# A two-layer hybrid decoder trunk on eight cores: half of the first chunk's copies on GpSimd's queue, norm squares added on GpSimd, merge gates three units ahead of their products

**Trace summary.** The page is one execution under the profiler, slowest core; times in us unless marked ns, Lnnn a source line. Parts: engine busy times, 40 slices in busy tenths (PEclk is TensorE's granted clock), DMA queues, the critical chain, the costliest instruction groups (busy, mean ns, idle before and its releaser), DMA issues.

```text
span 2232.4 us, 39811 instructions; the slowest of 8 cores (2221.3 to 2232.4 us)
## 1 busy us (share of the span) xinstructions
PE 2101.2 (94%) x13440; PEld 1020.0 (46%) x13440; DVE 1267.6 (57%) x2360; ACT 899.3 (40%) x1775; POOL 392.0 (18%) x529
## 2 busy tenths in 40 slices
PE   5998999999998999998998899999989979999997
PEld 2343444444443444444554445555545534455553
DVE  3545477723635487734653648785156455588823
ACT  3235255512235255532335425553133362365511
POOL 1000024410000024410000003442000000044410
PEclk9998999999998999999999999999999989999998
DMA  7743434434643444455885334333377533333334
GB/s 148 179 100 64 76 66 82 78 69 98 164 101 57 76 76 76 74 144 99 205 194 125 69 59 76 58 59 76 70 152 161 126 57 58 57 58 64 67 72 98
DMA packets 81318, 211.44 MB, mean 95 GB/s; under 512 B 16256, under 2 KB 31360, under 8 KB 80768
## 3 DMA queue, kind: packets, MB, share of 16 engines
q0 software_dynamic: 38880, 133.71, 34.0%
q1 hardware_dynamic: 36352, 64.03, 11.0%
q10 hardware_dynamic: 5888, 11.16, 1.7%
HBM read 284.79 MB, written 16.78 MB: 135 GB/s over the span
## 4 chain that ended last, share of the span: by engine, by line
PE 83%; DVE 5%; ACT 4%; issue 4%; DMA 2%; ACTq 1%; DVEq 0%; SPq 0%; POOL 0%; POOLq 0%
PE bank L600 30%; PE bank L429 29%; PE bank L647 14%; PE bank L500 6%; PE bank L460 2%; PE bank L418 2%; ACT sg L720 1%; DMA shift<-aext 1%; ACTq L676 1%; DVE wsum L1189 1%; PE bank L514 1%; DVE sg L1212 1%; DVE f L1189 1%; ACT sq L689 1%; ACT L833 1%
## 5 line engine op out<-in xcount | busy, mean ns | idle before, releaser
L600 PE MATMUL bank<-h,wslot 128*128 128x512 bf16 x2816 | 616.1, 379 | 3.9 <-DVE x L1231 2.7
L429 PE MATMUL bank<-h,wslot 128*128 128x510 bf16 (+1 forms) x2992 | 602.6, 355 | 17.0 <-DVE aext L1026 7.9
L600 PEld LDWEIGHTS bank<-h,wslot 128*128 128x128 bf16 x2816 | 271.3, 98 | 327.1 <-issue 5.8
L429 PEld LDWEIGHTS bank<-h,wslot 128*128 128x128 bf16 x2992 | 274.6, 99 | 319.0 <-issue 52.7
L1255 DVE SCALAR_TENSOR_TENSOR accg<-bank,fw,accg 128x510 f32<-128x510 f32 (+1 forms) x440 | 293.7, 667 | 102.1 <-ACT accg L901 102.0
L647 PE MATMUL bank<-act,wslot 128*128 128x510 bf16 (+1 forms) x1760 | 336.8, 348 | 0.0
L1340 POOL TENSOR_TENSOR act<-acc,gl 128x510 bf16<-128x510 f32 (+1 forms) x220 | 246.1, 1119 | 397.7 <-ACT gl L883 350.2
L1255 DVE SCALAR_TENSOR_TENSOR acc<-bank,fw,acc 128x510 f32<-128x510 f32 (+1 forms) x440 | 292.6, 665 | 11.8 <-ACT acc L901 11.4
L720 ACT ACTIVATE sg<-bank 128x510 f32<-128x510 f32 (+1 forms) x240 | 126.0, 532 | 315.7 <-PE bank L429 211.6
L689 ACT ACTIVATE sq<-x 128x510 bf16<-128x510 f32 (+1 forms) x184 | 99.8, 560 | 361.9 <-DVE x L1277 259.4
L647 PEld LDWEIGHTS bank<-act,wslot 128*128 128x128 bf16 x1760 | 160.7, 98 | 159.7
(11 more groups left out here) (93 smaller groups left out, 1590.0 us busy)
## 6 DMA issues: line engine op xcount, KB each, us to landing
wslot<-w_up POOLq DMA_DIRECT2D x88, 512.0 KB, 6.4
wslot<-w_in POOLq DMA_DIRECT2D x80, 512.0 KB, 7.1
shift<-aext SPq DMA_DIRECT2D x240, 105.1 KB, 3.1
wslot<-w_down POOLq DMA_DIRECT2D x32, 512.0 KB, 6.4
shift<-aext SPq DMA_DIRECT2D x240, 65.6 KB, 2.8
wslot<-w_conv_out POOLq DMA_DIRECT2D x16, 512.0 KB, 7.4
wslot<-w_out POOLq DMA_DIRECT2D x16, 512.0 KB, 7.2
wslot<-w_down POOLq DMA_DIRECT2D x16, 384.0 KB, 8.9
```

Source lines behind the costliest of these rows:

```text
L429: ins = nc.tensor.matmul(K.bank[b][:, 0:t.n], lhsT=w[:, kc, 128 * cc:128 * (cc + 1)], rhs=src[:, kc, t.lo:t.lo + t.n], start=(kc == 0), st ...
L600: return nc.tensor.matmul(K.bank[b][:, 0:2 + t.n if one else 10 * NWIN], lhsT=w[:, kc, 128 * cc:128 * (cc + 1)], rhs=rhs, start=(kc == 0), ...
```

**Timings so far.**

- time, median of 3 (lowest to highest): 2235.05 us (2234.34 to 2354.9)
- profiled execution: time, span: 2233.48 us, 2232.4 us
- cores, shortest to longest: 2221.3 to 2232.4 us
- mean granted TensorE clock of the cores: 0.978 to 0.982
- PE busy: 2101.2 us (94%), 13440 matmuls
- DVE, ACT, POOL busy: 1267.6 us (57%), 899.3 us (40%), 392.0 us (18%)
- chain that ended last, by engine: PE 83%, DVE 5%, ACT 4%, issue 4%, DMA 2%
- L418, the norms' matmuls: 200, 68.5 us busy, 33.7 us of idle time before them
- L1340, GpSimd's products of the ConvFFN: 220, 1119 ns each

**Computes.**

```python
def rmsnorm(x, g): return x * rsqrt(mean(x * x, -1) + EPS) * g

def layer(x, ...):                      # D = 1024, 2F = 5632, two layers, then a final rmsnorm
    h = rmsnorm(x, norm1_g)
    z = h @ w_in                        # D -> 5D: za, zg, zp, gate_a, gate_b
    a = za * sigmoid(zg)
    a = causal_dwconv(a, prev_conv, conv_dw)           # width 31
    a = silu(layernorm(a + conv_b)) @ w_conv_out
    p = multiscale_pool(zp) @ w_pool * pool_scale      # windows 2, 4, 8, 16
    m = sigmoid(gate_a) * a + sigmoid(gate_b) * p
    x = x + m @ w_out
    up = causal_dwconv(rmsnorm(x, norm2_g) @ w_up, prev_ffn, ffn_dw)   # width 3
    v, g = split(up)
    return x + (gelu(g) * v) @ w_down
```

**Change tried.** It has four parts. (1) For tiles 0 and 1 of every norm but the first layer's first, GpSimd adds up the squares of chunks 0 to 5 (`NADD = 6`) in a float32 buffer and writes the sum into the bfloat16 buffer of chunk 5's square; TensorE then makes three matmuls in place of eight. The additions stand between GpSimd's weight loads. (2) Groups 2 and 3 of chunk 0's shifted copies are issued by GpSimd ahead of the third `za` load, no longer by ScalarE. (3) In the merge `ga` of unit u is made ahead of `wco` of unit u - 3. (4) The final norm of the first group's last tile moves into the second group's beginning, and in the last layer the final norm of tile 1 is summed and applied earlier.

```diff
+NADD = 6
+def added(kind, G, l, t):
+    return t.idx < 2 and not (kind == "n1" and l == 0)
 def norm_sum(kind, G, l, c, t):
     i = (kind, G.idx, l, t.idx, c)
+    first = NADD - 1 if added(kind, G, l, t) else 0
+    if c < first:
+        return
...
-    pe.wait_ge(S["sq"], i)
+    if added(kind, G, l, t) and c == NADD - 1:
+        pe.wait_ge(S["na"], i)
+    else:
+        pe.wait_ge(S["sq"], i)
     nc.tensor.matmul(..., start=(c == first), stop=(c == NCH - 1))
@@ TensorE, merge
-            for u, (d, t) in enumerate(merge_units(G), len(mix_units(G))):
-                ...
-                b = take(("ga",) + i)
-                dense(b, wg, d % 2, K.h, t, "ga", i)
-                freed[b] = (S["sgc"], i)
-                b = take(("wco",) + i)
-                pe.wait_ge(S["cso"], (g, l, t.idx, NCH - 1))
-                dense(b, wc, d % 2, K.cs, t, "wco", i)
-                freed[b] = (S["gam"], i)
+            merge = merge_units(G)
+            for u in range(len(merge) + 3):
+                if u < len(merge):
+                    d, t = merge[u]
+                    ...
+                    b = take(("ga",) + i)
+                    dense(b, wg, d % 2, K.h, t, "ga", i)
+                    freed[b] = (S["sgc"], i)
+                if u >= 3:
+                    d, t = merge[u - 3]
+                    ...
+                    b = take(("wco",) + i)
+                    pe.wait_ge(S["cso"], (g, l, t.idx, NCH - 1))
+                    dense(b, wc, d % 2, K.cs, t, "wco", i)
+                    freed[b] = (S["gam"], i)
@@ TensorE, w_out and w_down
-                while len(pend) > (0 if t.idx < 2 else 3):
+                while len(pend) > (3 if t.idx > 1 else pend[0][3] == NADD - 1 if pend else 0):
                     norm_sum(*pend.pop(0))
...
-                    while kc == 8 and pend and t.idx < 2:
+                    while kc in (8, 16) and pend and t.idx < 2 and (kc == 16 or pend[0][3] != NADD - 1):
+                        norm_sum(*pend.pop(0))
+                    while kc == 8 and pend and (kind, t.idx, d) == ("fin", 2, 5):
                         norm_sum(*pend.pop(0))
@@ ScalarE
-            act.wait_ge(S["fha"], (g, l, 0))
-            ...
-            act.wait_ge(S["glu"], (g, l, 0, G.end))
-            shifted(nc.scalar, S["rina"], (g, l), K, G, 0, (2, 3))
@@ VectorE
+                if l == 0 and g > 0 and t.idx < 2:
+                    norm_part("fin", GROUPS[g - 1], 0, GROUPS[g - 1].tiles[-1], range(4 * t.idx, 4 * t.idx + 4))
                 gated(1, t)
...
-                elif kind == "fin" and G.last and t.idx == 2 and d in (5, 7):
-                    norm_part(kind, G, nl, G.tiles[1], range(2 * d - 10, 2 * d - 6))
+                elif kind == "fin" and G.last and t.idx == 2 and d > 4:
+                    norm_part(kind, G, nl, G.tiles[1], {5: (0, 1, 2, 3), 6: (4, 5), 7: (6, 7)}[d])
...
-            if kind == "fin":
+            if kind == "fin" and G.last:
                 norm(kind, G, nl, G.tiles[-1])
@@ GpSimd
+    def add_squares(count):
+        for _ in range(min(count, len(adds))):
+            kind, G, l, c, t = adds.pop(0)
+            ...
+            if last_add:
+                pool.wait_ge(*last_add.pop())
+            pool.wait_ge(S["sq"], i)
+            if c == 0:
+                P_.tensor_copy(out=acc, in_=sq).then_inc(S["na"].hit(i), 1)
+            else:
+                P_.tensor_tensor(out=sq if c == NADD - 1 else acc, in0=acc, in1=sq, op=ALU.add).then_inc(S["na"].hit(i), 1)
+            last_add.append((S["na"], i))
...
         gate_before(i)
+        if (kind, q) == ("uv", 1):
+            adds += [("n2", G, l, c, t) for c, t in by_tile(G) if t.idx < 2 and c < NADD]
+            add_squares(NADD + 2 if G.end == 1 else 2 * NADD)
+        elif (kind, q) in (("ug", 1), ("uv", 2)):
+            add_squares(2)
+        elif kind == "dn" and tag[4] == 0 and q > 1:
+            if q == 2:
+                nk, nl = ("n1", l + 1) if l + 1 < DEPTH else ("fin", 0)
+                adds += [(nk, G, nl, c, t) for c, t in down_units(G, l) if t.idx < 2 and c < NADD]
+            add_squares(2 * (q - 1))
+        elif kind == "za" and q < 2:
+            add_squares(5 - 4 * q)
+        if (kind, q) == ("za", 2):
+            ...
+            pool.wait_ge(S["glu"], (g, l, 0, GROUPS[g].end))
+            shifted(nc.gpsimd, S["rina"], (g, l), K, GROUPS[g], 0, (2, 3))
...
         load_weight(i)
```

More of the change, by code:

```diff
@@ L98 @@
         "sq sd sga cs zx sgb sgc lsq lm2 lln lsd av ag gl "
-        "rs hn fha fsa sha glu fhz fsz shz lvar lna lu lu2 cso et ps pb pm gat xo mask dcv vt1 vt gt1 gt hw hh am xd yf gam").split()
+        "rs hn fha fsa sha glu fhz fsz shz lvar lna lu lu2 cso et ps pb pm gat xo mask dcv vt1 vt gt1 gt hw hh am xd yf gam na").split()
 class P:
@@ L192, in __init__ @@
         self.lnB = sb("lnB", [128, MAXT], F32)
-        self.lnrest = sb("lnrest", [128, 4 * awid - 4 * MAXT])
+        self.nacc = [sb(f"nacc{i}", [128, TW], F32) for i in range(2)]
         with ExitStack() as six:
@@ L414, in norm_sum @@
             b = 6 + t.idx % 2
-            if c == 0 and b in freed:
+            if c == first and b in freed:
                 pe.wait_ge(*freed[b])
-        pe.wait_ge(S["sq"], i)
+        if added(kind, G, l, t) and c == NADD - 1:
+            pe.wait_ge(S["na"], i)
+        else:
+            pe.wait_ge(S["sq"], i)
         nc.tensor.matmul(K.bank[b][:, 0:t.n], lhsT=K.onesD[:, :], rhs=K.sq[sq_slot(K, i)][:, 0:t.n],
-                         start=(c == 0), stop=(c == NCH - 1)).then_inc(S["zsq"].hit(i), 1)
+                         start=(c == first), stop=(c == NCH - 1)).then_inc(S["zsq"].hit(i), 1)
         freed[b] = (S["sd"], (kind, G.idx, l, t.idx))
@@ L561, in pe_program @@
                             ln_sum(c, t2)
-            for u, (d, t) in enumerate(merge_units(G), len(mix_units(G))):
-                i = (g, l, d, t.idx)
-                wg, wc = weight("ga", g, l, d // 2), weight("wco", g, l, d // 2)
-                b = take(("ga",) + i)
-                dense(b, wg, d % 2, K.h, t, "ga", i)
-                freed[b] = (S["sgc"], i)
-                b = take(("wco",) + i)
-                pe.wait_ge(S["cso"], (g, l, t.idx, NCH - 1))
-                dense(b, wc, d % 2, K.cs, t, "wco", i)
-                freed[b] = (S["gam"], i)
+            merge = merge_units(G)
+            for u in range(len(merge) + 3):
+                if u < len(merge):
+                    d, t = merge[u]
+                    i = (g, l, d, t.idx)
+                    wg = weight("ga", g, l, d // 2)
+                    b = take(("ga",) + i)
[3 more added lines that the diff above has]
+                    d, t = merge[u - 3]
+                    i = (g, l, d, t.idx)
+                    wc = weight("wco", g, l, d // 2)
+                    b = take(("wco",) + i)
+                    pe.wait_ge(S["cso"], (g, l, t.idx, NCH - 1))
+                    dense(b, wc, d % 2, K.cs, t, "wco", i)
+                    freed[b] = (S["gam"], i)
                 for t2 in G.tiles[1:]:
                     for c in range(NCH):
-                        if u == square_hook(G, t2, c) + 1:
+                        if u + len(mix_units(G)) == square_hook(G, t2, c) + 1:
                             ln_sum(c, t2)
@@ L682, in act_program, with square @@
     sqs, sgs, accs, accgs, gls, rss = [], [], [], [], [], []
-    def square(key, src, n, sig):
+    def square(key, src, n, sig, early=False):
         i = len(sqs)
@@ L689, in square @@
         nc.scalar.activation(out=K.sq[i % 3][:, 0:n], in_=src, func=AF.Square).then_inc(S[sig].hit(key[1:] if sig == "lsq" else key), 1)
-        sqs.append((S["ls"], key[1:]) if sig == "lsq" else (S["zsq"], key))
+        sqs.append((S["ls"], key[1:]) if sig == "lsq" else (S["na" if early else "zsq"], key))
     def square_x(kind, G, l, c, t):
-        square((kind, G.idx, l, t.idx, c), K.x[:, c, t.lo:t.lo + t.n], t.n, "sq")
+        square((kind, G.idx, l, t.idx, c), K.x[:, c, t.lo:t.lo + t.n], t.n, "sq", added(kind, G, l, t) and c < NADD - 1)
     def root(kind, G, l, t):
@@ L781, in act_program @@
                         pooled(p, t)
-            act.wait_ge(S["fha"], (g, l, 0))
-            if G.has_s:
-                act.wait_ge(S["fsa"], (g, l, 0))
-            act.wait_ge(S["glu"], (g, l, 0, G.end))
-            shifted(nc.scalar, S["rina"], (g, l), K, G, 0, (2, 3))
             for t in second_tiles(G, l):
@@ L1341, in gate @@
                          in1=K.gl[K.bk.get(("gl",) + i, 0)][:, 0:t.n], op=ALU.mult).then_inc(S["am"].hit(i), 1)
+    adds, last_add = [], []
+    def add_squares(count):
+        for _ in range(min(count, len(adds))):
+            kind, G, l, c, t = adds.pop(0)
+            i = (kind, G.idx, l, t.idx, c)
+            sq, acc = K.sq[sq_slot(K, i)][:, 0:t.n], K.nacc[t.idx][:, 0:t.n]
+            if last_add:
[6 more added lines that the diff above has]
+            last_add.append((S["na"], i))
     def gate_before(i):
```

(9 more changed lines are left out.)

**Estimate beforehand.** TensorE, busy 94% of the span, was taken to bound the kernel. The terms gave 2235 - 17 - 8 - 3 + 44 = 2251 us, taken as 2246 us, range 2205 to 2266 us.

**Outcome.** New time over old: 1.017, so slower.

The changed kernel takes 2272.0 us (median of four, lowest 2271.0), the kernel before 2234.7 us beside it: ratio 1.017, 95% interval 1.015 to 1.019. It is slower by 37 us; the forecast was 2246 us in a range of 2205 to 2266. In some executions of every kernel the cores of one die show a lower granted clock and take longer (2375.7 us here); the ratios leave these out, and so does a time called undisturbed, which is given where it differs from the median of all.

What follows compares the result with a forecast made beforehand.

Steps and rivals of the forecast that it cites:

- The bound: Whole kernel: TensorE, busy 94% of the span, sets the time, which moves only where its stream shortens or waits differently.
- The gains: Down product's norm matmuls, 17 us; ScalarE's copies ahead of the second chunk's gates, 8 us; final norms at the tail, 3 us.
- The copies' part: Second chunk's gates: ScalarE no longer issues eight copies ahead of them, so the 7.9 us wait on aext should go.
- The 80 norm matmuls that went: Between the down product's runs of 22 matmuls: five of eight norm matmuls go, 0.21 us each, about 17 us.
- The tail: End of the kernel: the earlier final norms give perhaps 3 us.
- The additions might hold back weight loads: GpSimd's order: additions could delay the weight loads it also issues, ending at some 2290 us; slower had chance 0.06.
- The mechanism of the merge: Merge: six banks, three holding unread gates; third product and seventh gate wait, about 7 us per first-group layer, 15 per second-group layer.
- the merge's +44 us: Merge in all layers of both groups: the new order loses 44 us together, already net of the stalls filled.
- The last step: From the sum of 2251 us to 2246 us, since TensorE may slip less than worked out; range top 2266 us.

**Why the prediction was right in direction and wrong in size.**

The changed kernel took 2272.0 us where 2246 us was forecast, outside the range of 2205 to 2266. The main cause of the outcome is the merge's new order, which makes each gate three units ahead of its product. With that order alone put back the kernel took 2206.3 us, 65.7 us less; with that order alone in the kernel of before it took 2305.4 us, 71 us more. Everything else in the change gains 28 us. The step of the forecast that failed is the price of this order: +44 us, with every matmul behind a stall counted at full clock, where it measured +66; a further 5 us were taken off the sum without a row for it.

**The bound.** That TensorE sets the time was right: it is busy 92% of the span after, and every gain and loss was found in its stream.

**The gains, forecast as 17 + 8 + 3 = 28 us.** Measured 28 us together (2234.4 to 2206.3 with the merge's order put back). The copies' part, forecast 8 us, came out at about 5 us (2210.9 with ScalarE issuing them again as well, against 2206.3): the wait for `aext` at the gates, 7.9 us before, is nearly gone, but one of 3.9 us stands at the convolution in its place. The 80 norm matmuls that went, forecast as 17 us, are 17.0 us of TensorE's busy time (2101.2 to 2084.2 us with the merge's order put back). The tail, from the last down matmul to the end, shrank by 6.7 us where 3 us was forecast. The last two are read from the traces and were not run by themselves.

**The additions might hold back weight loads.** The forecast named this as the way to 2290 us. It did not happen: the 96 operations of the sums took 106.7 us of GpSimd's time, and the `w_up` stretches took 671.4 us against 671.2. TensorE waited for a sum in five places, 3.3 us together, and its waits for ScalarE's squares at the same norm matmuls fell from 31.6 to 26.1 us.

**The mechanism of the merge was right.** The forecast said that three gates waiting in six banks, and a ScalarE that reads each only behind the LayerNorm step of the unit before, would stall the third product and the seventh gate in the first group, and three to four units in a row in the second. In the first group's second layer the trace shows 4.0 us at the third product and 6.1 us at the seventh gate, and besides them 3.7 us at the third gate, where the old order had its 4.9 us stall for the LayerNorm (forecast to be filled in part), and 2.7 us at the sixth; over the span TensorE's wait for the gates is 67.2 us against 6.8. Letting ScalarE read a gate ahead of the LayerNorm step gave 2211.3 us, and eight banks in place of six 2226.5 us: the late read and the shortage of banks are both shown by taking them away.

**The term that was mis-sized is the merge's +44 us.** It measured +66. Forecast were 7 us for a layer of the first group and 15 for one of the second; with the new order the stretch from the first convolution to the last merge product is 12 to 15 and 20 to 25 us longer. The forecast counted every stall and every missing product at full clock, 1.72 us for eight matmuls. The waiting itself came near it: TensorE's waits for gates and LayerNorm were 67.2 us after and 8.0 + 9.9 us with the order put back, 49 us more. The rest is matmuls that ran at the lower of TensorE's two levels behind the stalls: 3.56 us for eight in place of 1.88, with a granted clock of 0.50 to 0.57 in those stretches. The clean pair for this is the kernel before with and without the new order, with the same 13440 matmuls in both. Its waits for gates and LayerNorm grew from 16.7 to 64.8 us (48 us more), and TensorE was busy for 2124.4 us in place of 2101.2 (23 us more), together the 71 us that it lost. Useless matmuls in the stalls brought the clock back to 1.00 in the second group's merges and made the kernel 18 us faster, to 2253.8 us, which shows that this part is the clock's and that idleness causes it. The Trainium skill, on the page "TensorE: Matmul & The Clock Gate", section "HAM oscillation — how this bites in real kernels", describes the same pattern for waits on DMA, bursts of matmuls with waits between, each burst starting at half clock; the traces here agree for the stalls of 3.69, 4.02 and 6.05 us, which are waits on ScalarE in place of DMA.

This could have been read beforehand. In the kernel before, the first group's second layer has one large stall in the merge, and the eight matmuls behind it already took twice their time:

```profile
703.22 3.56 PE L429 MATMUL bank<-cs,wslot 128*128 128x510 bf16 x8 [4.94 <-ACT cs L846]
```

**The last step was also wrong.** The sum gave 2251 us, and the forecast took 5 us off and drew the top of the range 15 us above the sum, on the argument that TensorE might slip less. No row supported either, and the measured time lies 21 us above the sum. What the sum left out, the matmuls at the lower clock, could only add time.

**What to carry to other kernels.**

Running a stage of work ahead of its consumer costs buffers for as long as the slowest reader leaves them full: before moving it, list for each buffer the instruction that frees it and what that instruction stands behind in its own engine's order. Here the order of two instructions on ScalarE took back 61 of the 66 us that the lead of three cost, and leaving the lead out took back all of them. And when a change adds stalls of several microseconds to TensorE, price the matmuls behind each at half clock as well, from a row of the kernel that already shows one.

**What was not expected of the hardware.**

Matmuls that compute nothing, put into TensorE's stalls, made the kernel 18 us faster (2272.0 to 2253.8 us), though they add 200 matmuls to the stream. Not every wait cost clock, and its length alone does not tell which: in the first group's second layer the eight matmuls behind a stall of 2.68 us took 1.88 us, and those behind stalls of 3.69, 4.02 and 6.05 us ran at a granted clock of 0.67, 0.50 and 0.56; but behind a stall of 2.79 us in the second group eight took 2.98 us, and behind one of 2.44 us, in the kernel where ScalarE reads a gate ahead, 3.28 us. And issuing a shifted copy took 0.5 us of GpSimd's time (32 in 15.7 us), no longer than of ScalarE's before (a median of 0.61 us), in an order that also holds the weight loads.
